# An 8-core two-layer decoder kernel: second token chunk in slices of contraction rows, half of the last unit's values projected in its own attention, a third buffer for gated outputs

## The chip, the cores and the metric

One Trainium2 chip; the kernel runs on 8 cores, and each core computes one of the 8 sequences of the batch on its own. A core has TensorE (PE; its weight loads are shown as PEld), VectorE (DVE), ScalarE (ACT), GpSimd (POOL), SyncE (SP, here only a DMA queue) and 16 DMA engines. SBUF has 128 partitions; PSUM has 8 banks of 128 x 512 fp32 (`pb0` to `pb7`). TensorE runs at 1.2 or 2.4 GHz; the profile shows the clock it was granted as a share of the full one. The metric is device microseconds of the slowest core. A fall of more than 2% counts as faster, a rise of more than 2% as slower.

## What is computed

Two layers on x (2048 tokens, 2048 channels, per core). Layer 0 is causal softmax attention with a per-head forget gate, 16 heads of 128; layer 1 is differential attention, 8 heads with two q/k maps each and 256-wide values. Cut to what matters:

```python
# layer 0
q, k, v, z, f = split(x @ w_in)
c = cumsum(log_sigmoid(f + b_f))
p = softmax(q @ k.T * scale + c_t - c_s, causal)
x = layer_norm(ALPHA * x + (p @ v * silu(z)) @ w_out)
# layer 1
q, k, v, z = split(x @ w_in)            # two maps (m = 0, 1) of q and k per head
a = softmax(s_0 + bias, causal) - lam * softmax(s_1 + bias, causal)
o = rms_norm(a @ v) * g * (1 - lambda_init)
x = layer_norm(ALPHA * x + (o * silu(z)) @ w_out)
```

Both layers thus project x onto four outputs (q, k, v, z), attend, multiply by the gate z, project with w_out and normalise.

## The kernel before, in words

**Data.** x lies in SBUF transposed (contraction rows on partitions, 16 row blocks `kc`), in two tensors of 1024 tokens; a "token chunk" `tc` is 512 tokens. The weights of q, k, v, z come in tiles of 256 columns, 2048 x 256, through three slots W0 to W2; tile n goes into slot `wslot(n)` (L270). A **unit** u is 256 columns of each of the four outputs, two heads of layer 0 or one of layer 1; each layer has 8 units.

**Interleaving.** A program written by hand gives every engine its instructions in a fixed order; semaphores hold an instruction back until what it reads is there. `merge` (L292) takes the steps of one unit's attention and puts between them the **quanta** of the next unit's projection. A quantum is four matmuls 128x512 (`proj_fm`, L480: q and k) or eight 128x256 (`proj_tm`, L502: v and z). A unit has 128 quanta: 32 each for q, k, v, z. One step of attention is one **tile** of 128 keys by up to 256 queries: the scores (`qk`, L678) into a PSUM bank, on the diagonal a mask or bias added by DVE (L692), the exponential by ACT (L700 in layer 0, L704 in layer 1), and two or three steps later the values (`pv`, L713) into the accumulators `pb4` to `pb7`. A unit has 144 tiles: eight query blocks I of 256, in each the two maps m, in each 2I+2 key tiles. At the end of each (I, m) DVE finishes the accumulators (L740 on in layer 0, L749 on in layer 1). The scores rotate over `pb0` and `pb1`, a quantum's output over `pb2` and `pb3` (`next_pbank`, L469). A q tile is copied out by ACT (L489), k and v by DVE (L491, L515); a z tile takes a tanh on ACT (L518) and then a multiplication on DVE (L519).

**How many quanta go where.** In the attention of units 0 to 5 all 128 quanta of the next unit are laid out: two behind each of the first 12 tiles, the rest evenly. In the attention of unit 6 only 96 quanta of unit 7 are (q, k, v: two behind each of 12 tiles, then 72 over 132 tiles). In the attention of unit 7 follow the 32 quanta of z (24 behind the first 12 tiles, 8 more up to tile 42) and, from tile 64 on, 16 quanta of the output projection (`epi_y`, L879). From tile 42 (`ZEND`) unit 7 rotates its scores over three banks, `pb0` to `pb2`, and all quanta after that go into `pb3`.

**Start.** Unit 0 is projected with nothing beside it. For its first token chunk `first_chunk` (L524) walks over slices of contraction rows (`FIRST`) and multiplies each slice of W and x as it lands, q and k in `pb0` to `pb3` (L531), v in `pb4` to `pb7` (L539). Chunks 1 to 3 go through `proj_fm` and `proj_tm`, one output tile after the other, each over all 16 row blocks. `fproj_block` (L392) projects the forget logits. The loads of x and W are issued on the POOL queue; some wait until an earlier group has landed (`after`).

**Epilogue.** Gated outputs are written to DRAM (`gd`; unit 7's on the ACT queue but for the last). For each block b of 128 tokens `load_g` (L856) brings the gated outputs back transposed, by two DMAs on the SP queue, into one of two buffers `gb`, the halves of a W slot. `epi_y` (L870) multiplies block b with a quarter p4 of w_out and adds the residual (L886); 16 such quanta are done in unit 7's attention already (blocks 0 and 1, p4 0 and 1). `epi_ln` normalises; in layer 0 the new x is cast by ACT (L935) and transposed by a DMA on SP (L936). The load for block b+2 is issued behind the matmuls of block b, ahead of the L936 of block b.

## Time and profile before

| | before |
|---|---|
| median of 3 runs | 3187.19 us |
| lowest, highest | 3002.34, 3239.75 us |
| the profiled execution | 3001.77 us |
| its span on the slowest core (core 3) | 3000.2 us |
| spans of the 8 cores | 2983.4 to 3000.2 us |
| PE busy | 2888.7 us, 96% of the span |
| ACT, DVE busy | 1234.6, 1118.3 us (41%, 37%) |

The profile is of one execution, on core 3. Busy times of PE are modelled from pipelined matmuls, so a stretch of full PE shows its work in its length, and the length of a stretch with known instructions is the better measure. A row of the chain or of the timeline gives start, duration, engine, line, operation, output<-input and count; a bracket behind it gives the idle time before it and what ended it.

### The profile page before, as it was taken

The numbers are of one execution on the slowest core, as the hardware profiler recorded it, in microseconds if no ns is written. First come the engines' busy times: TensorE is split into PE (matmuls) and PEld (weight loads), VectorE is DVE, ScalarE is ACT, GpSimd is POOL, SyncE is SP. The second block draws the span as 40 slices with busy tenths as digits, with TensorE's granted clock in tenths as the row PEclk, the third lists the DMA queues.
The fourth block names the chain that finished last, engine by engine and source line by source line (L and its number), as shares of the span: only waits on it lengthen the run. The fifth ranks groups of instructions, "written<-read, shape, count | busy, mean of one in ns | idle before, by whom it ended". The sixth has DMA issues, their size and how long they took to land.

```text
span 3000.2 us, 62910 instructions; the slowest of 8 cores (2983.4 to 3000.2 us)
## 1 busy us (share of the span) xinstructions
PE 2888.7 (96%) x21254; PEld 1958.7 (65%) x21254; DVE 1118.3 (37%) x2916; ACT 1234.6 (41%) x3162; POOL 166.2 (6%) x332
## 2 busy tenths in 40 slices
PE   6999999999999998899999999999999999997998
PEld 2758585868676767444475858676777767585443
DVE  0222323232323233454414343434444343544555
ACT  0145454545445555533203444434343444445322
POOL 2000000000000000000000000000000000001000
PEclk8999999999999999999999999999999999999999
DMA  9421535242422235388521133332424222124454
GB/s 135 87 50 35 79 68 85 55 76 54 77 52 52 51 79 180 82 242 208 153 43 36 35 54 60 55 59 55 74 51 78 49 50 49 40 67 161 163 190 154
DMA packets 241783, 256.94 MB, mean 86 GB/s; under 512 B 161560, under 2 KB 215360, under 8 KB 222272
## 3 DMA queue, kind: packets, MB, share of 16 engines
q0 software_dynamic: 41712, 180.47, 27.2%
q1 hardware_dynamic: 195952, 70.63, 10.5%
q8 instruction: 179, 2.93, 0.4%
q10 hardware_dynamic: 3808, 1.84, 0.2%
q14 instruction: 132, 1.08, 0.1%
HBM read 256.10 MB, written 82.32 MB: 113 GB/s over the span
## 4 chain that ended last, share of the span: by engine, by line
PE 88%; DMA 3%; issue 3%; DVE 3%; ACT 2%; SPq 0%; POOL 0%; DVEq 0%; ACTq 0%; POOLq 0%
PE pb L502 29%; PE pb L480 27%; PE pb L879 13%; PE pb L713 11%; PE pb L678 8%; DMA W<-gt_d 1%; DMA W<-w_in 1%; DMA H<-x_t 1%; ACT M L700 1%; DVE pb L692 1%; ACT M L704 1%; ACT M L518 0%; DVE M L776 0%; DVE rin L749 0%; DVE M L757 0%
## 5 line engine op out<-in xcount | busy, mean ns | idle before, releaser
L502 PE MATMUL pb<-W,H 128*128 128x256 bf16 x8128 | 1031.6, 273 | 0.0
L480 PE MATMUL pb<-H,W 128*128 128x512 bf16 x4032 | 991.2, 380 | 5.6 <-DMA H<-x_t 5.6
L502 PEld LDWEIGHTS pb<-W,H 128*128 128x128 bf16 x8128 | 792.2, 98 | 88.7 <-issue 0.6
L713 PE MATMUL pb<-H,M 128*128 128x129 bf16 (+1 forms) x4352 | 704.9, 248 | 0.7 <-ACT M L700 0.4
L700 ACT ACTIVATE M<-pb,L 128x256 bf16<-128x256 f32 (+1 forms) x1152 | 501.5, 461 | 461.2 <-PE pb L678 289.3
L678 PE MATMUL pb<-H 128*128 128x256 bf16 (+1 forms) x2304 | 602.8, 267 | 59.8 <-ACT M L704 33.5
L704 ACT ACTIVATE M<-pb 128x256 bf16<-128x256 f32 (+1 forms) x1152 | 404.4, 370 | 588.3 <-PE pb L678 279.7
L480 PEld LDWEIGHTS pb<-H,W 128*128 128x128 bf16 x4032 | 388.8, 98 | 326.1 <-issue 11.2
L713 PEld LDWEIGHTS pb<-H,M 128*128 128x128 bf16 x4352 | 423.7, 98 | 189.1 <-issue 1.7
L879 PE MATMUL pb<-H,W 128*128 128x512 bf16 x2048 | 453.9, 382 | 12.9 <-DMA W<-gt_d 11.8
L879 PEld LDWEIGHTS pb<-H,W 128*128 128x128 bf16 x2048 | 200.4, 98 | 253.4 <-issue 22.5
L678 PEld LDWEIGHTS pb<-H 128*128 128x128 bf16 x2304 | 225.5, 98 | 136.3 <-issue 95.0
L519 DVE SCALAR_TENSOR_TENSOR H<-M,pb 128x512 bf16<-128x512 f32 x128 | 88.0, 688 | 355.9 <-ACT M L518 349.4
L515 DVE CAST H<-pb 128x512 bf16<-128x512 f32 x126 | 87.3, 693 | 277.9 <-PE pb L502 228.2
L692 DVE TENSOR_TENSOR pb<-pb,L 128x128 f32<-128x128 f32 (+1 forms) x368 | 120.2, 342 | 163.8 <-PE pb L678 162.0
L491 DVE CAST H<-pb 128x512 bf16<-128x512 f32 x126 | 87.1, 691 | 206.2 <-PE pb L480 192.8
L489 ACT ACTIVATE H<-pb 128x512 bf16<-128x512 f32 x126 | 74.9, 596 | 154.3 <-PE pb L480 132.5
L692 DVE TENSOR_TENSOR pb<-pb,nmask 128x128 f32<-128x128 f32 x256 | 72.1, 296 | 167.5 <-PE pb L678 166.9
L896 ACT ACTIVATE M<-E 128x512 bf16<-128x512 f32 x96 | 60.2, 627 | 135.4 <-DVE E L886 132.5
L518 ACT ACTIVATE M<-pb 128x512 f32<-128x512 f32 x128 | 76.4, 597 | 84.1 <-PE pb L502 71.3
L740 DVE RECIPROCAL rin<-pb 128x1 f32<-128x1 f32 x256 | 42.3, 165 | 171.3 <-PE pb L713 127.2
L886 DVE SCALAR_TENSOR_TENSOR E<-E,pb 128x512 f32<-128x512 f32 x96 | 64.1, 685 | 106.3 <-PE pb L879 106.0
(96 smaller groups left out, 1016.4 us busy)
## 6 DMA issues: line engine op xcount, KB each, us to landing
W<-w_in POOLq DMA_DIRECT2D x61, 1024.0 KB, 8.5
wob<-w_out POOLq DMA_DIRECT2D x8, 2048.0 KB, 22.6
H<-wob POOLq DMA_DIRECT2D x16, 1024.0 KB, 12.5
...
E<-x POOLq DMA_DIRECT2D x12, 1024.0 KB, 6.2
...
x1d<-E POOLq DMA_DIRECT2D x12, 1024.0 KB, 4.8
```

Of the source, the lines that this page charges most:

```text
L480: ins = e.matmul(pb[bk][:, :], lhsT=W[slot][:, kc, m * 128:(m + 1) * 128], rhs=half_slice(Xn, kc, tc * 512, (tc + 1) * 512), start=(kc == ...
L491: P.op("dve", lambda e, dst=dst, bk=bk: e.tensor_copy(out=dst, in_=pb[bk][:, :]), reads=rPB(bk), writes=rd)
L502: ins = e.matmul(pb[bk][:, bb * 256:(bb + 1) * 256], lhsT=half_slice(Xn, kc, b * 128, (b + 1) * 128), rhs=W[slot][:, kc, :], start=(kc == ...
L515: P.op("dve", lambda e: e.tensor_copy(out=dst, in_=src), reads=rPB(bk), writes=o.rv(2 * bp, 2 * bp + 2))
L518: P.op("act", lambda e: e.activation(out=t, in_=pb[bk][:, :], func=AF.Tanh, scale=0.5), reads=rPB(bk), writes=r_th[bp % 2])
L519: P.op("dve", lambda e: e.scalar_tensor_tensor(out=o.z[:, 2 * bp:2 * bp + 2, :].rearrange("p b c -> p (b c)"), in0=t, scalar=1.0, in1=pb[b ...
L678: P.op("pe", lambda e: e.matmul(pb[bank][:, 0:w], lhsT=o.k[:, m, j * 128:(j + 1) * 128], rhs=o.q[:, m, q0:q0 + w], start=True, stop=True), ...
L692: P.op("dve", lambda e: e.tensor_tensor(out=pb[bank][:, 0:hi], in0=pb[bank][:, 0:hi], in1=add, op=ALU.add), reads=r_add, writes=rPB(bank))
L700: P.op("act", lambda e: e.activation(out=Pt[s][:, 0:w], in_=src, func=AF.Exp, bias=bsel[:, m, j, 2 * I:2 * I + 1], scale=SCALE), reads=rPB ...
L704: P.op("act", lambda e: e.activation(out=Pt[s][:, 0:w], in_=src, func=AF.Exp, scale=SCALE), reads=rPB(bank), writes=r_Pt(s, 0, w))
L713: P.op("pe", lambda e, k=k, out=out, rhs=rhs, i=i: e.matmul(out, lhsT=Pt[s][:, k * 128:(k + 1) * 128], rhs=rhs, start=(j == 0), stop=(j == ...
L879: ins = e.matmul(pb[bk][:, :], lhsT=gb[s][:, kc, :], rhs=half_slice(Wn, kc, p4 * 512, (p4 + 1) * 512), start=(kc == 0), stop=(kc == KC - 1))
```

## The change

1. **Start.** `first_chunk` takes the chunk and its slices as arguments and is called a second time for tokens 512 to 1023, in four slices of four row blocks; the forget logits of blocks 0 to 7 follow both. The loads of chunk 1 wait for one group earlier than before; those of chunks 2 and 3, which waited for nothing, now wait for the load two before them.
2. **Units 6 and 7.** Unit 6's attention gets 80 quanta of unit 7 (24 behind the first 12 tiles, 56 over 132 tiles) and unit 7's the other 48 and the same 16 of the output projection. Unit 7 takes them two behind each of the first 10 tiles and then 44 over the 136 steps that are left, in the order `LAST`. Three banks for the scores from tile 14 (`ZEND`) and one bank for the quanta from step 10.
3. **Epilogue.** A third buffer `gb` in the tile L; the load for block 2 is issued at step 60 of unit 7, and behind block b comes the load for block b+3. To make room the bias load of layer 1 moves from behind block 4 to behind block 14, `gb` 0 and 1 from the slot of v to that of k, layer 1's weights take the slots in rising order, and a scratch tile of layer 1's last unit moves to L. `load_res(2)` moves from step 90 to 112.

```diff
-            return n % 3 if n < 32 else (2, 1, 0)[(n - 32) % 3]
+            return n % 32 % 3
...
-            def first_chunk(o):
-                for k0, k1 in FIRST:
+            def first_chunk(o, tc, slices):
+                t0, b0 = tc * 512, tc * 4
+                for k0, k1 in slices:
...
-                                                   rhs=half_slice(Xn, kc, 0, 512), start=(kc == 0), stop=(kc == KC - 1))
+                                                   rhs=half_slice(Xn, kc, t0, t0 + 512), start=(kc == 0), stop=(kc == KC - 1))
...
-            ZEND = 42
+            ZEND = 14
+            LAST = ((0, 0), (0, 1), (0, 2), (0, 3), (1, 0), (1, 1), (1, 2), (1, 3), (0, 4), (0, 5), (1, 4), (0, 6), (1, 5), (0, 7), (1, 6), (1, 7))
...
-                    first_chunk(o)
+                    first_chunk(o, 0, FIRST)
+                    first_chunk(o, 1, [(k0, k0 + 4) for k0 in range(0, KC, 4)])
...
-                    for tc in range(4):
+                    for b in range(8):
+                        fproj_block(b)
+                    for tc in range(2, 4):
...
+                if u == 7:
+                    for isz, bp in LAST:
+                        yield from proj_tm(wslot(n0 + 2 + isz), o, isz, bp)
+                    return
...
-                merge(attn_unit(6), 146, p7, due(12, 96), early(6))
+                merge(attn_unit(6), 146, p7, due(12, 80), early(6))
...
-                          ZEND + 1: (lambda: pbank.update(of=(3,)),),
-                          90: (lambda: load_res(2),),
+                          10: (lambda: pbank.update(of=(3,)),),
+                          60: (lambda: load_g(2),),
+                          112: (lambda: load_res(2),),
...
-                merge(attn_unit(7), 147, rest(), lambda i: min(2 * i, 24 + max(0, min(8, (i - 12) * 8 // (ZEND - 12)))) + max(0, min(16, (i - 64) * 16 // 76)), events)
+                merge(attn_unit(7), 147, rest(), lambda i: min(64, min(2 * i, 20) + max(0, i - 10) * 44 // 136), events)
...
-            gslot = wslot(32 * li + 30)
+            gslot = wslot(32 * li + 29)
+            glo = 1312 if fox else 1024
...
+            gb.append(L[:, glo:glo + 2048].rearrange("p (k t) -> p k t", k=KC))
...
-                s = b % 2
+                s = b % 3
...
-                    if b + 2 < NB:
-                        load_g(b + 2)
+                    if b + 3 < NB:
+                        load_g(b + 3)
...
-            prev.append([load_x(1, k0, k0 + 4, prev[-2])])
+            prev.append([load_x(1, k0, k0 + 4, prev[-3])])
         for tc in (2, 3):
-            load_x(tc, 0, 8)
-            load_x(tc, 8, 16)
+            for k0 in (0, 8):
+                prev.append([load_x(tc, k0, k0 + 8, prev[-2])])
...
-        l0.epilogue({4: load_bias, 8: load_w, 12: load_w})
+        l0.epilogue({8: load_w, 12: load_w, 14: load_bias})
```

How instructions move, at three places. First PE in unit 0, from the end of the first token chunk (L531 and L539 are the first chunk's matmuls, L392 the forget logits, L480 q and k, L502 v). Before:

```order
L531 MATMUL pb<-H,W 128x512 x8
L539 MATMUL pb<-W,H 128x256 x8
L392 MATMUL pb<-L,H 128x16 x64
L480 MATMUL pb<-H,W 128x512 x64
L502 MATMUL pb<-W,H 128x256 x64
```

Now (the lines have moved by one; the two rows of 16 are one slice of chunk 1, of which there are four):

```order
L532 MATMUL pb<-H,W 128x512 x8
L540 MATMUL pb<-W,H 128x256 x8
L532 MATMUL pb<-H,W 128x512 x16
L540 MATMUL pb<-W,H 128x256 x16
...
L392 MATMUL pb<-L,H 128x16 x128
```

Chunk 1's q, k and v are now computed together, slice by slice, and the forget logits of both chunks stand behind them.

Second PE in unit 7 of layer 0, tiles 23 to 26 (`pb` with its bank number; scores are the rows with `<-H3` alone). Before:

```order
L678 MATMUL pb1<-H3 128x128
L502 MATMUL pb3<-W1,H1 128x256 x8
L713 MATMUL pb6<-H3,M 128x129
L713 MATMUL pb7<-H3,M 128x129
L678 MATMUL pb0<-H3 128x256
...
L678 MATMUL pb1<-H3 128x256
...
L678 MATMUL pb0<-H3 128x256
L502 MATMUL pb3<-W1,H1 128x256 x8
```

Now, tiles 22 to 25 (L687 is the scores, L722 the values):

```order
L687 MATMUL pb1<-H3 128x256
L502 MATMUL pb3<-W0,H1 128x256 x8
L722 MATMUL pb6<-H3,M 128x129
L722 MATMUL pb7<-H3,M 128x129
L687 MATMUL pb2<-H3 128x128
...
L687 MATMUL pb0<-H3 128x256
...
L687 MATMUL pb1<-H3 128x256
L502 MATMUL pb3<-W1,H1 128x256 x8
```

A quantum stands behind every third tile in place of every third or fourth, the scores use three banks, and a v tile (W0) and the z tile after it (W1) go into the same bank `pb3`.

Third the SP queue at the end of layer 0 (L859 and L861 are `load_g`, L727 the last gated output of unit 7, L372 the first of three loads for layer 1, L936 and now L951 the transpose of the new x). Before:

```order
L859 DMA_TRANSPOSE W0<-gd 128x4x128
L861 DMA W0<-gt_d 128x1536
L727 DMA gd<-M 128x2x256
L372 DMA L<-lam_q 128x256
...
L859 DMA_TRANSPOSE W0<-gd 128x4x128
L861 DMA W0<-gt_d 128x1536
L936 DMA_TRANSPOSE H1<-M 128x16x128
```

Now:

```order
L874 DMA_TRANSPOSE W2<-gd 128x4x128
L876 DMA W2<-gt_d 128x1536
L874 DMA_TRANSPOSE L<-gd 128x4x128
L876 DMA L<-gt_d 128x1536
L736 DMA gd<-M 128x2x256
L372 DMA L<-lam_q 128x256
...
L874 DMA_TRANSPOSE W2<-gd 128x4x128
L876 DMA W2<-gt_d 128x1536
L951 DMA_TRANSPOSE H1<-M 128x16x128
```

The load for block 2 now stands ahead of the last gated output of unit 7, and every later load stands one block earlier against PE.

## Rows read from the trace of the kernel before

**Rows 1.** The page, part 1: busy time, share of the span, instructions.
```profile
PE 2888.7 (96%) x21254; PEld 1958.7 (65%) x21254; DVE 1118.3 (37%) x2916; ACT 1234.6 (41%) x3162; POOL 166.2 (6%) x332
```

**Rows 2.** Windows: stretch; length, busy PE, PEld, DVE, ACT, POOL; clock, DMA share, GB/s.
```profile
49.62:82.95 33.33, 27.72 (x256) 16.24 (x257) 3.82 (x8) 1.19 (x2) 3.18 (x6) 0.85 0.99 163
877.79:1021.66 143.87, 142.96 (x1185) 104.13 (x1185) 41.52 (x122) 72.03 (x161) 2.36 (x5) 1.00 0.25 53
1021.66:1139.06 117.40, 116.83 (x929) 79.13 (x929) 36.42 (x115) 64.96 (x153) 3.40 (x7) 1.00 0.29 73
...
1162.09:1183.39 21.30, 16.01 (x152) 12.32 (x150) 7.28 (x26) 13.65 (x33) 0.00 (x0) 1.00 0.46 147
...
1196.29:1238.39 42.10, 35.38 (x292) 22.25 (x293) 11.81 (x44) 30.09 (x77) 0.00 (x0) 1.00 0.03 7
1238.39:1463.75 225.36, 213.55 (x960) 95.12 (x961) 118.66 (x213) 80.08 (x173) 16.52 (x31) 0.97 0.81 215
2373.34:2532.64 159.30, 156.86 (x1187) 114.52 (x1185) 65.86 (x182) 65.75 (x193) 9.83 (x21) 1.00 0.24 47
2532.64:2665.83 133.19, 129.87 (x931) 88.63 (x929) 60.83 (x175) 60.64 (x185) 10.29 (x22) 1.00 0.26 65
...
2689.97:2737.83 47.86, 32.65 (x228) 21.98 (x226) 23.79 (x73) 23.65 (x75) 7.77 (x16) 0.89 0.58 210
2737.83:2782.29 44.46, 40.57 (x292) 26.41 (x293) 19.80 (x63) 26.66 (x85) 3.14 (x7) 1.00 0.16 57
2782.29:2989.70 207.41, 207.36 (x961) 93.82 (x960) 120.30 (x218) 53.68 (x161) 15.90 (x30) 1.00 0.54 179
```

**Rows 3.** Who waited for whom, PE: us in total, times, longest.
```profile
PE pb L678 <- ACT M L704: 33.5, 51, 3.1
...
PE pb L678 <- ACT M L700: 17.6, 46, 0.9
PE pb L879 <- DMA W<-gt_d: 11.8, 3, 5.8
```

**Rows 4.** Timeline of the start: the last slice of chunk 1, forget logits.
```profile
60.76 13.75 PE L480 MATMUL pb<-H,W 128*128 128x512 bf16 x52 [1.60 <-DMA H<-x_t]
...
81.33 1.76 PE L392 MATMUL pb<-L,H 128*128 128x16 bf16 x64
```

**Rows 5.** Chain of waits in order of time: chunk 2 of unit 0.
```profile
83.10 13.83 PE pb L480 x64
96.93 6.99 PE pb L502 x64
```

**Rows 6.** DMA issues by line: count, KB each, median us to landing.
```profile
H<-x_t POOLq DMA_DIRECT2D x4, 1024.0 KB, 23.0
```

**Rows 7.** Timeline, unit 7 of layer 0: quanta, two then three banks.
```profile
1169.08 1.03 PE L502 MATMUL pb<-W,H 128*128 128x256 bf16 x8
...
1171.37 1.03 PE L502 MATMUL pb<-W,H 128*128 128x256 bf16 x8
...
1201.56 1.02 PE L879 MATMUL pb<-H,W 128*128 128x512 bf16 x4
...
1203.68 1.02 PE L879 MATMUL pb<-H,W 128*128 128x512 bf16 x4
```

**Rows 8.** Timeline, unit 7 of layer 0: a z tile leaves its bank.
```profile
1172.50 0.60 ACT L518 ACTIVATE M<-pb 128x512 f32<-128x512 f32 x1 [0.34 <-PE pb L713]
...
1173.21 0.69 DVE L519 SCALAR_TENSOR_TENSOR H<-M,pb 128x512 bf16<-128x512 f32 x1 [1.67 <-ACT M L518]
```

**Rows 9.** Timeline, PE, unit 7 of layer 1: a wait at a block's end.
```profile
2696.11 0.22 PE L678 MATMUL pb<-H 128*128 128x128 bf16 x1 [3.07 <-ACT M L704]
```

**Rows 10.** Timeline, PE, epilogue of layer 0: its two long waits.
```profile
1271.36 113.60 PE L879 MATMUL pb<-H,W 128*128 128x512 bf16 x512 [5.18 <-DMA W<-gt_d]
1390.80 58.36 PE L879 MATMUL pb<-H,W 128*128 128x512 bf16 x256 [5.84 <-DMA W<-gt_d]
```

**Rows 11.** Chain of waits: the load that ended the second wait.
```profile
1372.49 18.06 DMA W<-gt_d
```

More of the change, by code:

```diff
@@ L538, in g @@
                             for kc in range(k0, k1):
-                                ins = e.matmul(pb[4 + b][:, 0:256], lhsT=half_slice(Xn, kc, b * 128, (b + 1) * 128),
+                                ins = e.matmul(pb[4 + b][:, 0:256], lhsT=half_slice(Xn, kc, t0 + b * 128, t0 + (b + 1) * 128),
                                                rhs=W[2][:, kc, :], start=(kc == 0), stop=(kc == KC - 1))
                             return ins
-                        P.op("pe", g, reads=rW(2, k0, k1) + rX(Xn, k0, k1, b * 128, (b + 1) * 128), writes=rPB(4 + b))
+                        P.op("pe", g, reads=rW(2, k0, k1) + rX(Xn, k0, k1, t0 + b * 128, t0 + (b + 1) * 128), writes=rPB(4 + b))
                 for m in range(2):
-                    P.op("act", lambda e, m=m: e.activation(out=o.q[:, m, 0:512], in_=pb[m][:, :], func=AF.Copy), reads=rPB(m), writes=o.rq(m, 0, 512))
-                    P.op("dve", lambda e, m=m: e.tensor_copy(out=o.k[:, m, 0:512], in_=pb[2 + m][:, :]), reads=rPB(2 + m), writes=o.rk(m, 0, 512))
+                    P.op("act", lambda e, m=m: e.activation(out=o.q[:, m, t0:t0 + 512], in_=pb[m][:, :], func=AF.Copy), reads=rPB(m), writes=o.rq(m, t0, t0 + 512))
+                    P.op("dve", lambda e, m=m: e.tensor_copy(out=o.k[:, m, t0:t0 + 512], in_=pb[2 + m][:, :]), reads=rPB(2 + m), writes=o.rk(m, t0, t0 + 512))
                 for b in (3, 0, 1, 2):
-                    P.op("dve", lambda e, b=b: e.tensor_copy(out=o.v4[:, b, :, 0:128], in_=pb[4 + b][:, 0:256].rearrange("p (m c) -> p m c", m=2)),
-                         reads=rPB(4 + b), writes=o.rv(b, b + 1))
+                    P.op("dve", lambda e, b=b: e.tensor_copy(out=o.v4[:, b0 + b, :, 0:128], in_=pb[4 + b][:, 0:256].rearrange("p (m c) -> p m c", m=2)),
+                         reads=rPB(4 + b), writes=o.rv(b0 + b, b0 + b + 1))
             NQ = 128
-            ZEND = 42
+            ZEND = 14
+            LAST = ((0, 0), (0, 1), (0, 2), (0, 3), (1, 0), (1, 1), (1, 2), (1, 3), (0, 4), (0, 5), (1, 4), (0, 6), (1, 5), (0, 7), (1, 6), (1, 7))
             def ones(o):
@@ L647, in attn_unit @@
                     ov = ov_w
-                    r_ov = lambda k0, k1: rW(0, 2 * k0, 2 * k1)
+                    r_ov = lambda k0, k1: rL(k0 * 512, k1 * 512)
                 else:
@@ L845, in units, with part @@
                           17: (lambda: load_g(0), lambda: load_g(1), lambda: load_wo(0), lambda: load_wo(1), lambda: load_wo(2), lambda: load_wo(3)),
-                          ZEND + 1: (lambda: pbank.update(of=(3,)),),
-                          90: (lambda: load_res(2),),
+                          10: (lambda: pbank.update(of=(3,)),),
+                          60: (lambda: load_g(2),),
+                          112: (lambda: load_res(2),),
                           100: (load_lb,)}
-                merge(attn_unit(7), 147, rest(), lambda i: min(2 * i, 24 + max(0, min(8, (i - 12) * 8 // (ZEND - 12)))) + max(0, min(16, (i - 64) * 16 // 76)), events)
+                merge(attn_unit(7), 147, rest(), lambda i: min(64, min(2 * i, 20) + max(0, i - 10) * 44 // 136), events)
                 pbank["of"] = tuple(range(8))
-            gslot = wslot(32 * li + 30)
+            gslot = wslot(32 * li + 29)
+            glo = 1312 if fox else 1024
             gb = [W[gslot][:, 8 * k:8 * k + 8, :].rearrange("p a c -> p (a c)").rearrange("p (k t) -> p k t", k=KC) for k in range(2)]
-            r_gb = [rW(gslot, 8 * k, 8 * k + 8) for k in range(2)]
+            r_gb = [rW(gslot, 8 * k, 8 * k + 8) for k in range(2)] + [rL(glo, glo + 2048)]
+            gb.append(L[:, glo:glo + 2048].rearrange("p (k t) -> p k t", k=KC))
             def load_g(b):
-                s = b % 2
-                lo = 8 * s * 512
+                s = b % 3
+                def part(k0, k1):
+                    if s == 2:
+                        return rL(glo + k0 * 128, glo + k1 * 128)
+                    return [("W%d" % gslot, 8 * s * 512 + k0 * 256, 8 * s * 512 + k1 * 256)]
                 P.dma("sp", "gb%d" % s, lambda e: e.dma_start_transpose(out=gb[s][:, GE:KC, :], in_=gd[b * 128:(b + 1) * 128, GE * 128:D]),
-                      reads=rS("gd", (b // 2) * 8 + GE // 2, (b // 2) * 8 + 8), writes=[("W%d" % gslot, lo + GE * 256, lo + KC * 256)])
+                      reads=rS("gd", (b // 2) * 8 + GE // 2, (b // 2) * 8 + 8), writes=part(GE, KC))
                 P.dma("sp", "gp%d" % s, lambda e: e.dma_start(out=gb[s][:, 0:GE, :], in_=gt_d[b]),
-                      reads=rS("gt_d", 0, GE), writes=[("W%d" % gslot, lo, lo + GE * 256)])
+                      reads=rS("gt_d", 0, GE), writes=part(0, GE))
             def load_res(b):
@@ L870, in epi_y @@
             def epi_y(b, p4):
-                s = b % 2
+                s = b % 3
                 xr = xres[xbuf(b)]
```

4 lines of the change are left out of this document (2 added, 2 removed).

## The prediction

> **What bounds the kernel now.** I read the page first: PE is busy 96% of the span, no other engine over 41% [rows 1]. So a gain can come only where PE waits, or works at the lower clock. Next the windows, one per stage [rows 2]. Units 0 to 5 are full: the last of them in layer 0 takes 143.87 us. The waits of PE have two main parts [rows 3]: 33.5 and 17.6 us of scores (L678) waiting for ACT's exponentials in layers 1 and 0, nearly all in the two stretches of unit 7 that have few quanta, and 11.8 us of the output projection waiting for gated outputs. The start adds a stretch at a mean clock of 0.85 [rows 2]. These are the three places that the change touches.
>
> **Prices.** A chunk's 16 quanta of 128x512 take 13.83 us, 8 of 128x256 take 6.99 [rows 5]: 0.87 us a quantum. A full unit of layer 0 is 128 quanta and 144 tiles in 143.87 us [rows 2], so a tile costs PE (143.87 - 111.4)/144 = 0.226 us; in layer 1, from 159.30 us, 0.333.
>
> **The change, part by part.** The sum is made against the profiled execution's 3001.77 us, which is within 0.02% of the lowest run shown and 5.8% under their median; the forecast is for an execution like it.
>
> *Start.* From the first forget logits at 49.62 to chunk 2 at 82.95 PE needs 33.33 us [rows 2] for one chunk (13.83 + 6.99) and two blocks of logits (2 x 1.76 [rows 4]), 24.3 us at full clock. The rest, 9.0 us, goes with whole output tiles that wait for the last slice (it lands at 60.76 [rows 4]), and with the lower clock. In slices only a quarter of the chunk, 5.2 us, is left after that landing, so PE's own work ends it: gain 9.0. Chunk 2 is then wanted 9 us earlier, at 74. Four loads of 1024 KB asked for together took 23.0 us [rows 6], 5.8 each; the two that chunk 2 needs would land 11.5 us after 60.76, at 72.3, just in time. If they took all 23.0 (83.8), nothing is gained and 0.8 lost. Chunk 1's earlier loads also compete with chunk 0's last slices. I take **-8** (+1 to -9), near the end where the two come first in the queue. The added waits stand on the POOL queue; behind them are only weight loads that wait for PE anyhow.
>
> *Unit 6.* 16 quanta leave: -13.9 us if PE sets the pace. But 56 quanta over 132 tiles makes 36 gaps of two tiles and 20 of three, where 72 made gaps of one and two. Scores rotate over two banks here, so ACT can only be two tiles ahead. Unit 7's thin stretch shows what a gap of three costs then: from 1169.08 to 1171.37, 2.29 us [rows 7], where PE's work is 0.87 + 3 x 0.226 = 1.55. That loses 0.74 x 20 = 14.8 us, all that was saved; with gaps of two, unit 6 before ran at 117.40 us [rows 2], within 1.5 us of its 96 quanta and 144 tiles. The shown gap holds diagonal tiles, which have DVE in the chain, so I take 12 lost: **-2** in layer 0 (+1 to -14). In layer 1 a tile gives the chain 0.11 us more, so half of it, 6: **-8** (+1 to -14).
>
> *Unit 7 of layer 0*, 99.33 us from 1139.06 to 1238.39 [rows 2]. Afterwards: ten tiles with two quanta, 10 x (0.226 + 1.74) = 19.7. Then 40 gaps of three and 4 of four. In three banks a gap of four took 2.12 us, from 1201.56 to 1203.68 [rows 7], against 1.77 of PE work; a gap of three lies between its PE work, 1.55, and 2.12 less a tile, 1.89. I take 1.65, since each tile less gives ACT less to catch up: 40 x 1.65 + 4 x 2.12 = 74.5. Ends of blocks: the stretch with 80 tiles and 16 quanta takes 42.10 us [rows 2], its PE work 32.0, its gaps 0.35 more each (5.6), which leaves 4.5 us for six ends; 13 ends in denser filling, taken at 0.45, are 6. Last the one bank for quanta. A z tile's quantum ends at 1172.40 [rows 7]; tanh starts at 1172.50, the DVE step ends at 1173.90 [rows 8]. The bank is free 2.5 us after the quantum's start, the next quantum is due after 1.65: 0.9 of waiting at four z tiles, and at six v or output tiles, which DVE empties alone in about 0.7, some 0.2: 4.5 us. Sum 104.7, so **+5**; the bounds are PE's work alone, 88.8 (-11), and gaps of 1.89 with twice the ends and waits (+25). On this the Trainium skill (Perfetto Trace Analysis, Optimizing Tensor Performance) says that independent matmul groups should rotate through different PSUM banks, so that emptying one overlaps the next group; by it this part is a loss, and the second rival below is what it would make of the sum.
>
> *Unit 7 of layer 1*, 116.46 us from 2665.83 to 2782.29. Afterwards 10 x (0.333 + 1.74) + 40 x 1.87 + 4 x 2.20 = 104.3 of PE work. The late stretch had three banks and took 44.46 us against 40.6 of work [rows 2], 0.65 for each of six ends: 13 ends, 8.5. The stretch before it took 47.86 us against 24.3 of work, 15.2 of it idle and the rest at a clock of 0.89 [rows 2]; its longest wait, 3.07 us [rows 9], stands at a block's end, where DVE finishes accumulators before it gets to the bias that the scores need. More quanta don't shorten that queue: I keep 4 us of it. Bank 3: 3. Sum 119.8, **+3** (-12, or with the last three terms doubled +19).
>
> *Epilogue of layer 0.* 960 matmuls take 225.36 us, in layer 1 961 take 207.41 [rows 2]: 18 us lost. They are the waits of 11.8 [rows 3] and the half clock behind them: 512 matmuls in 113.60 us and 256 in 58.36 [rows 10], where 0.216 each gives 110.5 and 55.3. With a third buffer each load is asked for when it was, but wanted a block (13.8 us) later. The slowest took 18.06 us [rows 11] and came 5.84 too late [rows 10]; it now has 8 us to spare. The load for block 2 leaves the crowd altogether. **-17** (-7 if only the first wait goes, -18). The bias load moves from block 4 to 14, used a unit of projections later: 0. Layer 1's epilogue already runs at full pace: 0. The slot renumbering frees each slot no later than before: 0. `load_res(2)`, asked for 22 steps later, is still over 30 steps and two blocks ahead of its use: 0.
>
> Sum: -8 - 2 + 5 - 17 - 8 + 3 = -26: 3001.8 - 26 = **2976 us**. All lower ends give 2924, all upper ends 3042.
>
> **Rivals.**
> 1. *The thin stretches fill up completely*: both units run at PE's pace, start and epilogue gain all, 2924; with half of the units' part 2950. For it: waits on ACT are 51 us and three banks come 28 tiles earlier. Against: the measured gap of three in two banks. Chance 0.2.
> 2. *One bank makes it slower.* Every reuse of bank 3 stops PE, the scores behind it come late, ACT runs dry, and the chain has to start again, as at the wait of 3.07 us [rows 9]. Ten reuses a unit, two units: 61 us less the 7 counted, 3030. It decides against the change from 33/20 = 1.65 us a reuse. For it: PE takes its instructions in order, and the row of a z tile. Against: in the thin stretch ACT is busy for 13.65 of 21.30 us and DVE for 7.28 [rows 2]. Chance 0.08. By the skill's rule on banks this rival is the one to expect; the rows bear out the delay, not its size.
> 3. *Gated outputs stay late*: transposes and weights crowd SP and the DMA engines (0.81 busy [rows 2]), only the first wait goes: 2986. Chance 0.12.
> 4. *The slices do nothing*: the wait moves from chunk 1 to chunk 2, whose loads now queue: 2984 to 2985. Chance 0.12.
>
> My own case, 2962 to 2992, has 0.48.
>
> **The numbers.** About 2% (60 us) is what a measurement of this kernel tells from no change. Faster than 2942 needs rival 1 nearly whole: 0.06. Slower than 3062 needs rival 2 at over its price: 0.02. Within: 0.92. The range leaves out the lower half of rival 1 and most of rival 2: 2946 to 3003.
>
> **What would show it.** Chunk 2 should start near 74 us, not 83. Unit 6 should shrink by far less than 14 us in layer 0, with new waits of scores for ACT. Unit 7 should be longer than 99.3 and 116.5, with waits of quanta for L518 and L519. The epilogue of layer 0 should last 208 to 210 us without a wait for gated outputs. Unit 6 shorter by 13 us, or unit 7 under 95, would prove my reading of the banks wrong; a wait of chunk 2 for x, the start.

## The result

| | before | after |
|---|---|---|
| profiled execution | 3001.77 us | 2980.14 us |
| its span on the slowest core (core 3 in both) | 3000.2 us | 2978.6 us |
| spans of the 8 cores | 2983.4 to 3000.2 us | 2969.3 to 2978.6 us |
| executions with no die held up | 3001.8, 3002.3, 3006.8 us | 2980.1, 2980.9, 2981.2 us |
| ratio of the times | 1 | 0.9932, 95% interval 0.9915 to 0.9948 |

The kernel is 0.7% faster, within 2%: 21.6 us between the profiled executions, where 26 were forecast. Executions in which one die was held up at a lower clock occur with either kernel (before's median of 3187 is one of them) and are left out of the ratio.

The windows of the changed kernel, one stretch each, their columns as in [rows 2]: the start from the end of chunk 0 to chunk 2, the last full unit of layer 0, units 6 and 7 and the epilogue of layer 0, then units 6 and 7 and the epilogue of layer 1.

```profile
50.50:80.53 30.03, 27.18 (x257) 16.44 (x257) 4.36 (x11) 1.19 (x2) 2.64 (x5) 0.86 0.97 156
...
877.85:1021.72 143.87, 142.96 (x1185) 104.12 (x1185) 41.52 (x122) 72.03 (x161) 2.37 (x5) 1.00 0.25 53
1021.72:1138.65 116.93, 104.87 (x801) 66.74 (x801) 33.71 (x111) 65.76 (x153) 3.48 (x8) 1.00 0.29 73
1138.65:1239.46 100.81, 91.47 (x864) 73.46 (x864) 33.08 (x116) 62.26 (x152) 4.67 (x9) 0.98 0.41 132
1239.46:1446.66 207.20, 207.20 (x961) 93.92 (x962) 119.42 (x219) 79.97 (x173) 16.53 (x31) 1.00 0.84 225
2515.67:2643.34 127.67, 118.71 (x802) 74.97 (x800) 58.43 (x171) 61.17 (x185) 10.29 (x22) 1.00 0.28 67
2643.34:2760.60 117.26, 104.61 (x865) 81.50 (x864) 58.55 (x178) 58.47 (x184) 12.82 (x26) 1.00 0.35 113
2760.60:2968.00 207.40, 207.38 (x962) 93.83 (x960) 120.90 (x220) 53.69 (x161) 15.90 (x30) 1.00 0.53 176
```

Against [rows 2] core 3 reads: start and units 0 to 5, up to unit 6 of layer 0, 1021.66 before and 1021.72 after, **nothing**; unit 6 117.40 to 116.93, -0.5; unit 7 99.33 to 100.81, +1.5; epilogue 225.36 to 207.20, **-18.2**; unit 6 of layer 1 133.19 to 127.67, -5.5. Its unit 7 ends at 2760.6 us and so takes 117.3 us, +0.8; the rest is the same within 0.2. The sum is -21.6. Of it 13.3 us came off PE's busy time, with the same count of instructions and a mean granted clock on this core of 0.995 instead of 0.992, and 8.3 off its idle time. The page, part 1, answers to [rows 1]:

```profile
PE 2875.4 (97%) x21254; PEld 1955.6 (66%) x21254; DVE 1116.9 (37%) x2918; ACT 1236.1 (41%) x3162; POOL 166.1 (6%) x332
```

Who waited for whom on PE (us in total, times, longest), answering to [rows 3]. L687 are the scores, L713 and L709 the exponentials of layers 1 and 0, L519 and L749 steps of DVE, L894 the output projection:

```profile
PE pb L687 <- ACT M L713: 29.1, 50, 2.2
PE pb L532 <- DMA H<-x_t: 22.7, 5, 11.6
PE pb L687 <- ACT M L709: 16.5, 39, 0.9
PE pb L687 <- DVE H L519: 3.8, 2, 2.1
PE pb L502 <- DVE rin L749: 3.3, 4, 1.0
PE pb L502 <- DVE rin L758: 2.2, 3, 0.8
PE pb L894 <- DVE E L901: 2.1, 4, 0.9
```

The 11.8 us for gated outputs are gone altogether. The waits for exponentials shrank little: they moved, from unit 7 into unit 6. The view cut to unit 7 of layer 0, before and now:

```profile
PE pb L678 <- ACT M L700: 11.7, 31, 0.9
```
```profile
PE pb L687 <- ACT M L709: 1.4, 6, 0.3
```

In unit 6 of layer 0 there were none before; now they are the largest, and the view cut to that unit shows it:

```profile
PE pb L687 <- ACT M L709: 10.0, 20, 0.9
PE pb L687 <- DVE M L750: 1.9, 2, 1.0
```

Twenty waits, and there are 20 gaps of three tiles. Of the two waits of scores for L519 one is new; the other stood before too, at the first score of layer 1:

```profile
PE pb L678 <- DVE H L519: 1.7, 1, 1.7
```

Where the start's gain went is seen on PE's timeline. Before, chunk 0's last matmuls:

```profile
47.27 1.63 PE L539 MATMUL pb<-W,H 128*128 128x256 bf16 x8
```

Now:

```profile
44.69 3.38 PE L532 MATMUL pb<-H,W 128*128 128x512 bf16 x8 [3.97 <-DMA H<-x_t]
49.46 1.03 PE L540 MATMUL pb<-W,H 128*128 128x256 bf16 x8 [1.39 <-DMA W<-w_in]
52.67 6.51 PE L532 MATMUL pb<-H,W 128*128 128x512 bf16 x16 [2.18 <-DMA H<-x_t]
...
71.17 3.62 PE L532 MATMUL pb<-H,W 128*128 128x512 bf16 x16
...
80.53 14.91 PE L480 MATMUL pb<-H,W 128*128 128x512 bf16 x64
...
103.89 13.97 PE L480 MATMUL pb<-H,W 128*128 128x512 bf16 x64
...
158.18 0.27 PE L687 MATMUL pb<-H 128*128 128x256 bf16 x1 [2.06 <-DVE H L519]
```

The slices do work as meant: only the first of chunk 1 waits, the others follow at PE's pace. But chunk 0's last slices land late, chunk 1's first one too; its 16 matmuls take 6.51 us, the fourth slice's 3.62. The windows of the waits before it and of the slice itself give the clock: busy 1.36 of 3.54 us, then a mean of 0.54, mostly the lower of the two levels. The third window is the beginning of chunk 2.

```profile
49.46:53.00 3.54, 1.36 (x9) 0.81 (x10) 1.42 (x4) 0.00 (x0) 0.57 (x2) 0.82 0.88 135
52.67:59.02 6.35, 6.35 (x16) 2.21 (x17) 0.00 (x0) 0.00 (x0) 1.05 (x2) 0.54 0.94 168
80.53:83.00 2.47, 2.47 (x14) 0.92 (x11) 0.00 (x0) 0.00 (x0) 0.00 (x0) 0.61 1.01 212
```

Chunk 2 starts at 80.5, not 74. Chunk 0 ends at 50.5 instead of 48.9, 1.6 us later; the first slice then waits 2.2 and takes 2.9 longer than the fourth: 6.7 us, which is all that is missing. Behind that, chunk 2 runs partly at the lower clock on this core: its 64 matmuls of q and k take 14.91 us, chunk 3's 13.97. And at 158.18 the first score of all waits 2.06 us for the DVE step of unit 0's last z tile. Before, the same score started at 157.44 with no wait, while that step was still to come:

```profile
157.44 0.27 PE L678 MATMUL pb<-H 128*128 128x256 bf16 x1
```
```profile
158.83 0.69 DVE L519 SCALAR_TENSOR_TENSOR H<-M,pb 128x512 bf16<-128x512 f32 x1 [3.13 <-ACT M L518]
```

That z tile lay in another bank then. Chunk 1 no longer takes six tiles from the rotation `next_pbank` over four banks, which shifts all later tiles of unit 0 by two.

One core is not the chip, and the time is that of the slowest. The same marks on all 8 cores, read from the trace of each (us; mean, then the latest or longest core; "6+7" is units 6 and 7 together, mean):

| kernel | chunk 2 starts | first score | 6+7, layer 0 | epilogue, layer 0 | 6+7, layer 1 | span |
|---|---|---|---|---|---|---|
| before | 80.4, 84.3 | 154.8, 158.6 | 215.3 | 219.0, 226.6 | 250.4 | 2990.9, 3000.2 |
| after | 75.3, 80.5 | 152.3, 158.2 | 216.8 | 207.6, 208.3 | 245.1 | 2973.7, 2978.6 |
| e1_rotation | 75.8, 79.7 | 150.4, 154.0 | 216.5 | 208.2, 208.2 | 244.8 | 2970.6, 2974.4 |
| e2_chain | 72.2, 75.0 | 149.6, 153.4 | 217.3 | 207.4, 207.5 | 245.2 | 2971.0, 2975.2 |
| e3_two_gated | 76.1, 79.8 | 153.1, 157.0 | 217.1 | 215.4, 221.9 | 245.4 | 2982.4, 2990.7 |
| e4_two_banks | 75.4, 79.5 | 152.2, 156.3 | 238.2 | 207.4, 207.5 | 259.3 | 3008.0, 3011.8 |
| e5_split96 | 75.5, 79.2 | 152.4, 155.9 | 215.4 | 207.4, 207.5 | 246.1 | 2972.4, 2976.1 |
| e6_old_start | 79.6, 82.9 | 154.1, 157.3 | 216.7 | 209.6, 211.9 | 246.2 | 2978.3, 2984.4 |
| e7_old_loads | 72.3, 75.3 | 149.9, 153.7 | 217.1 | 207.4, 207.5 | 245.3 | 2971.4, 2975.9 |
| e8_both | 73.0, 78.8 | 147.9, 153.8 | 216.5 | 208.2, 208.2 | 244.8 | 2968.1, 2973.8 |
| e10_third_bank | 73.3, 77.5 | 148.5, 152.5 | 209.4 | 207.3, 207.4 | 244.4 | 2958.8, 2962.4 |

In the mean of the cores chunk 2 does start 5.0 us earlier; the first score 2.5; on the latest core 0.4 is left. The epilogue gained 11.4 in the mean and 18.3 on the longest. The slowest core of before was one with a late start and the longest epilogue; the slowest of after is simply the one with the latest start.

### The profile page after: what moved, and what is told of

Read it like the earlier page. It is cut to its first block, busy times and chain, and to the rows that moved or that the text cites. A ratio compares the mean times of both kernels' runs of the same rounds, so it can differ in the third digit from the quotient of the medians.

```text
span 2978.6 us, 62935 instructions; the slowest of 8 cores (2969.3 to 2978.6 us)
## 1 busy us (share of the span) xinstructions
PE 2875.4 (97%) x21254; PEld 1955.6 (66%) x21254; DVE 1116.9 (37%) x2918; ACT 1236.1 (41%) x3162; POOL 166.1 (6%) x332
## 4 chain that ended last, share of the span: by engine, by line
PE 91%; issue 3%; DVE 2%; ACT 2%; DMA 2%; POOL 0%; DVEq 0%; ACTq 0%; POOLq 0%
PE pb L502 29%; PE pb L480 27%; PE pb L894 15%; PE pb L722 11%; PE pb L687 8%; DMA W<-w_in 1%; DVE pb L701 1%; ACT M L709 1%; ACT M L713 1%; PE pb L532 1%; DMA H<-x_t 0%; ACT M L518 0%; DVE rin L758 0%; DVE M L785 0%; PE pb L540 0%
## 5 line engine op out<-in xcount | busy, mean ns | idle before, releaser
L502 PE MATMUL pb<-W,H 128*128 128x256 bf16 x8064 | 1024.6, 273 | 5.8 <-DVE rin L749 3.3
L480 PE MATMUL pb<-H,W 128*128 128x512 bf16 x3968 | 974.4, 379 | 0.0
L502 PEld LDWEIGHTS pb<-W,H 128*128 128x128 bf16 x8064 | 784.7, 98 | 95.3 <-issue 8.4
L722 PE MATMUL pb<-H,M 128*128 128x129 bf16 (+1 forms) x4352 | 698.0, 247 | 0.0
L709 ACT ACTIVATE M<-pb,L 128x256 bf16<-128x256 f32 (+1 forms) x1152 | 502.5, 461 | 466.3 <-PE pb L687 293.6
L687 PE MATMUL pb<-H 128*128 128x256 bf16 (+1 forms) x2304 | 599.0, 267 | 57.1 <-ACT M L713 29.1
L713 ACT ACTIVATE M<-pb 128x256 bf16<-128x256 f32 (+1 forms) x1152 | 404.7, 370 | 587.4 <-PE pb L687 275.8
L480 PEld LDWEIGHTS pb<-H,W 128*128 128x128 bf16 x3968 | 382.3, 98 | 310.7 <-issue 1.3
L722 PEld LDWEIGHTS pb<-H,M 128*128 128x128 bf16 x4352 | 422.5, 98 | 187.1 <-issue 0.2
L894 PE MATMUL pb<-H,W 128*128 128x512 bf16 x1408 | 311.0, 379 | 4.2 <-DVE E L901 2.1
L687 PEld LDWEIGHTS pb<-H 128*128 128x128 bf16 x2304 | 225.1, 98 | 127.6 <-issue 90.8
L894 PEld LDWEIGHTS pb<-H,W 128*128 128x128 bf16 x1408 | 136.9, 98 | 164.5 <-issue 5.8
L519 DVE SCALAR_TENSOR_TENSOR H<-M,pb 128x512 bf16<-128x512 f32 x128 | 87.9, 688 | 348.8 <-ACT M L518 346.0
L515 DVE CAST H<-pb 128x512 bf16<-128x512 f32 x124 | 85.9, 693 | 264.8 <-PE pb L502 215.7
L894 PE MATMUL pb<-H,L 128*128 128x512 bf16 x640 | 139.8, 379 | 0.0
L489 ACT ACTIVATE H<-pb 128x512 bf16<-128x512 f32 x124 | 73.8, 597 | 125.8 <-PE pb L480 104.3
L894 PEld LDWEIGHTS pb<-H,L 128*128 128x128 bf16 x640 | 62.6, 98 | 75.5
L518 ACT ACTIVATE M<-pb 128x512 f32<-128x512 f32 x128 | 76.4, 597 | 79.7 <-PE pb L502 72.0
```

Of the source, the lines that this page charges most:

```text
L480: ins = e.matmul(pb[bk][:, :], lhsT=W[slot][:, kc, m * 128:(m + 1) * 128], rhs=half_slice(Xn, kc, tc * 512, (tc + 1) * 512), start=(kc == ...
L502: ins = e.matmul(pb[bk][:, bb * 256:(bb + 1) * 256], lhsT=half_slice(Xn, kc, b * 128, (b + 1) * 128), rhs=W[slot][:, kc, :], start=(kc == ...
L515: P.op("dve", lambda e: e.tensor_copy(out=dst, in_=src), reads=rPB(bk), writes=o.rv(2 * bp, 2 * bp + 2))
L518: P.op("act", lambda e: e.activation(out=t, in_=pb[bk][:, :], func=AF.Tanh, scale=0.5), reads=rPB(bk), writes=r_th[bp % 2])
L519: P.op("dve", lambda e: e.scalar_tensor_tensor(out=o.z[:, 2 * bp:2 * bp + 2, :].rearrange("p b c -> p (b c)"), in0=t, scalar=1.0, in1=pb[b ...
L687: P.op("pe", lambda e: e.matmul(pb[bank][:, 0:w], lhsT=o.k[:, m, j * 128:(j + 1) * 128], rhs=o.q[:, m, q0:q0 + w], start=True, stop=True), ...
```

## Experiments

All are edits of the changed kernel. In each, two or more theories were priced ahead. The ratio of the changed kernel to the one before lies between 0.9915 and 0.9948; the intervals of e1, e2 and e5 to e9 overlap that, so their run times alone don't tell them from it, and what they show rests on the stages. e3, with two buffers, and e10 lie clear of it.

**The rotation of the banks** (e1_rotation).

```diff
-            pbank = {"n": 0, "of": (0, 1, 2, 3) if fox else tuple(range(8))}
+            pbank = {"n": 2 if fox else 0, "of": (0, 1, 2, 3) if fox else tuple(range(8))}
```

> The changed kernel with one number changed: the rotation of the four projection banks of layer 0 starts two banks further on, so that the last z tile of unit 0 again lies in bank 2 or 3 and not in the bank of the first score. Theory (the start's remaining lead of 1.5 to 2.4 us is used up by the first score's wait of 2.06 us for that tile): the wait goes, the last projection of unit 0 runs into the first score, unit 6 of layer 0 starts near 1019.7 us instead of 1021.72, and the run takes 2978 to 2979 us against the changed kernel's 2980 to 2981. Rival (unit 0's attention is paced by something else, its bias or its exponentials, so the lead is lost a little later): unit 6 of layer 0 still starts at 1021.5 to 1022, the run takes 2980 to 2981.

Measured: 2975.2 to 2978.7 us in five runs, median 2976.16, ratio 0.9922 (0.9909 to 0.9936). On core 3 the last projection runs into the score, here on PE's timeline, and no wait stands there:

```profile
152.80 1.15 PE L502 MATMUL pb<-W,H 128*128 128x256 bf16 x9
153.78 0.27 PE L687 MATMUL pb<-H 128*128 128x256 bf16 x1
```

From chunk 2 to the first score it is 74.6 us in the mean instead of 77.0 (before 74.4). The theory holds; the spans are 3.1 us shorter in the mean. That is more than the wait: in the changed kernel the first matmuls behind it ran at the lower clock on five of the eight cores, here on none. Core 1 and core 3 of the changed kernel:

```profile
150.09 3.57 PE L480 MATMUL pb<-H,W 128*128 128x512 bf16 x8
```
```profile
158.31 1.89 PE L480 MATMUL pb<-H,W 128*128 128x512 bf16 x8
```

**The release of chunk 1's loads** (e2_chain).

```diff
-            prev.append([load_x(1, k0, k0 + 4, prev[-3])])
+            prev.append([load_x(1, k0, k0 + 4, prev[-2])])
```

> The changed kernel with the old release of chunk 1's four token loads: each waits for the slice before the one before it, as before the change, not for one slice earlier; chunks 2 and 3 stay chained. Theory (loads released a slice early take bandwidth from chunk 0's last slices, and that cost 1.6 us at chunk 0's end, 2.2 us of waiting and part of the 3.0 us at half clock): chunk 0 ends near 48.9 us again (50.5 in the changed kernel), chunk 2 starts at 77.5 to 79 us instead of 80.5, unit 6 of layer 0 starts 1.5 to 3 us earlier, 2977 to 2979 us. Rival (the DMA engines are full all the time, so the order of the loads only moves the wait): chunk 0 ends earlier but chunk 1's slices come as much later, chunk 2 starts within 0.7 us of 80.5, 2980 to 2981 us.

Measured: 2976.8 to 2977.6 us in five runs, ratio 0.9924 (0.9911 to 0.9938). Chunk 2 starts at 72.2 us in the mean, 3.1 earlier, on the latest core at 75.0, 5.5 earlier. On core 3 it starts at 74.48, where the forecast had it. Its timeline shows what the first slice costs behind a single wait:

```profile
49.58 3.61 PE L532 MATMUL pb<-H,W 128*128 128x512 bf16 x16 [1.53 <-DMA H<-x_t]
...
74.48 5.69 PE L480 MATMUL pb<-H,W 128*128 128x512 bf16 x19
```

Loads released a slice early delay those that chunk 0 waits for, as the theory has it; one of the runs below disagrees. The five profiles with the changed release have chunk 2 at 75.3 to 76.1 in the mean, four with slices and the old release (e2, e7, e8, e10) at 72.2 to 73.3, the fifth (e9, cores 0 to 3) at 74.6.

**Old release of all token loads,** slices kept (e7_old_loads): the edit of e2_chain, and chunks 2 and 3 unchained.

```diff
-                prev.append([load_x(tc, k0, k0 + 8, prev[-2])])
+                load_x(tc, k0, k0 + 8)
```

> The changed kernel with the slices of chunk 1, but all token loads released as before the change: chunk 1's four each behind the slice before the one before it, chunks 2 and 3 without a wait. Theory (only the early release of chunk 1's loads hurt; the chain on chunks 2 and 3 is of no weight, because their loads in any case come behind chunk 1's): chunk 2 starts at 71.5 to 73.5 us in the mean of the cores, as with the released chain alone (72.2; 75.3 in the changed kernel), 2975 to 2978 us. Rival (unchained loads of chunks 2 and 3 take bandwidth from chunk 1's last slices): chunk 2 starts at 74 to 77 us, slices 3 and 4 of chunk 1 wait for x_t, 2978 to 2982 us.

Measured: 2977.1 and 2977.5 us, ratio 0.9922 (0.9901 to 0.9944), chunk 2 at 72.3 in the mean. The chain on chunks 2 and 3 is of no weight; the added waits on the POOL queue neither helped nor hurt.

**The start undone** (e6_old_start): the second call of `first_chunk` taken out, `range(1, 4)` for `range(2, 4)`, the forget logits of chunk 1 behind its own projections again, and the old release of all token loads.

> The changed kernel with the start undone: chunk 1 by whole output tiles and all token loads released as before the change. Theory (on the slowest core the start gained nothing, on the mean core 2.5 us at the first score; the wait of the first score for the last z tile belongs to the new start alone): first score at 154.8 us in the mean of the cores (152.3 in the changed kernel) and at 157 to 159 on the slowest, no wait of it for L519; 2979 to 2983 us. Rival (the start is worth what was forecast, and something else on the way to unit 6 grew by it): 2985 to 2989 us.

Measured: 2983.3 to 2986.0 us, ratio 0.9948 (0.993 to 0.9965). By the medians (2985.2 and 2980.9) the new start is worth 4.4 us after all, nearer to the rival. By the stages it is less: the first score comes at 154.1 us in the mean, 1.8 later, as the theory has it, and another 2.0 stand in the epilogue, which I had not priced and which is no part of the start. Core 1's timeline shows the first output tile behind unit 7 waiting for the last accumulators:

```profile
1240.47 13.97 PE L893 MATMUL pb<-H,W 128*128 128x512 bf16 x64 [1.85 <-DVE M L749]
```

Undoing the start turned the rotation back, and the epilogue's first tile fell on an accumulator's bank. Before, 0.97 us were waited there too, for L741. So the six tiles that left the rotation cost the changed kernel 2 us at the first score, where four banks rotate, and save it 1 us against before, 1.9 against this run, at the epilogue, where eight do. Over four banks six tiles are a shift by two, over eight they are not: e1_rotation, two banks further on, waits 0.8 us there.

**Rotation and release together** (e8_both).

> The changed kernel with both small edits: the rotation of the projection banks two further on, and the old release of chunk 1's loads. Theory (they remove different losses, a wait of 2.1 us behind the start and 3.4 us, mean of the cores, in it): first score at 146.5 to 148 us in the mean of the cores (152.3 changed, 150.4 and 149.6 with one edit) and at 150 to 152 on the slowest; 2970 to 2973 us. Rival (the gains overlap, the slowest core stays where it was with one of them): first score of the slowest at 153 to 154, 2975 to 2977 us.

Measured: 2972.9 to 2975.4 us, ratio 0.9911 (0.9896 to 0.9927), between the two expectations. First score at 147.9 in the mean, as expected, 153.8 on the latest core, as the rival has it: that core (0) still meets two waits in a row and the low clock behind them:

```profile
48.01 1.03 PE L540 MATMUL pb<-W,H 128*128 128x256 bf16 x8 [1.66 <-DMA W<-w_in]
50.57 6.51 PE L532 MATMUL pb<-H,W 128*128 128x512 bf16 x16 [1.52 <-DMA H<-x_t]
```

The gains add in the mean at the first score: 4.4 us, where the single edits gave 1.9 and 2.7. By the medians of the runs they give 7 us, the single edits 4.7 and 4.0.

**Rotation set at three places,** with the old release (e9_rotations).

```diff
-            pbank = {"n": 0, "of": (0, 1, 2, 3) if fox else tuple(range(8))}
+            pbank = {"n": 2 if fox else 4, "of": (0, 1, 2, 3) if fox else tuple(range(8))}
...
-                pbank["of"] = tuple(range(8))
+                pbank.update(of=tuple(range(8)), n=7)
```

> The changed kernel with the old release of chunk 1's loads and with the rotation of the projection banks set at three places: layer 0 begins two banks further on, layer 1 four further on, and the first output tile after unit 7 takes bank 0 in both layers, which the quanta and not the accumulators used. Theory (where the rotation stands at a boundary decides whether the first matmul behind it waits for a bank that is still being read; layer 1's first score waits 1.7 us, the first output tiles of layer 0 about 0.8): against the run with the rotation of layer 0 alone (2973 to 2975 us) layer 0's epilogue goes from 208.2 to 207.4 us, units 0 to 5 of layer 1 from 1068.9 to 1067.2; 2970 to 2973 us. Rival (these waits cover one another's place, PE catches up behind them): the two stages stay within 0.3 us, 2973 to 2975 us.

Measured: 2970.3 to 2973.2 us in five runs, and 2998.9 in the one profiled, ratio 0.9918 (0.9891 to 0.9944); in that one cores 4 to 7 lost 8 to 24 us in stretches where cores 0 to 3 lost nothing, so the stages are those of cores 0 to 3. The epilogue of layer 0 takes 207.3 us, units 0 to 5 of layer 1 1067.0 instead of 1068.9: both as the theory says.

**Two buffers for gated outputs** (e3_two_gated): `s = b % 2`, `load_g(b + 2)` and no load for block 2 in unit 7.

> The changed kernel with two buffers for gated outputs again, each block's load asked for two blocks ahead. Theory (the whole 18 us gained in layer 0's epilogue are the waits for gated outputs and the lower clock behind them): the two waits of 5 to 6 us for gt_d come back, the epilogue of layer 0 takes 223 to 227 us instead of 207.2, layer 1's stays, and the run takes 2996 to 2999 us. Rival (a part of the gain came from the thinner crowd of transfers: the load of residual rows 22 steps later, the bias load ten blocks later): the epilogue takes 212 to 218 us, the run 2985 to 2992 us.

Measured: 2992.2 to 3004.8 us in six runs, ratio **0.9998** (0.9985 to 1.0011): without the third buffer nothing of the change's gain in time is left (in the mean of the cores of the profiled execution, 8.5 of 17.2 us are). On the slowest core (7) PE waits in the epilogue:

```profile
PE pb L893 <- DMA W<-gt_d: 4.9, 1, 4.9
PE pb L893 <- DVE lnst L928: 2.8, 1, 2.8
```

The second line names L928, but the matmul that waited needs the load of gt_d too, which landed 0.24 us before it started: it is a wait for gated outputs as well. By time the theory holds. By stage the epilogue is longer by 7.8 us in the mean and up to 14.5, and 3.6 shorter in the mean than before; as the profiled execution is the fastest of the six, it is not shown whether a part came from something else.

**Two banks for scores, two for quanta** in unit 7 (e4_two_banks): `ZEND = 999` and no `pbank.update(of=(3,))`.

> The changed kernel with the scores of unit 7 in two banks and the quanta in two banks from its first to its last tile; order and number of the quanta as changed. Theory (a gap of three tiles costs 2.29 us with two score banks and about 1.65 with three; the one bank for quanta costs some 4 us a unit): 44 gaps at 0.64 more each, less 4, make unit 7 of layer 0 about 24 us longer (125 us instead of 100.8), of layer 1 10 to 20 us longer (127 to 137 instead of 117.3); 3010 to 3025 us. Rival (reuse of the single bank is the larger cost, 1.65 us or more each): unit 7 gets shorter by 5 to 10 us in each layer, 2960 to 2975 us. Between them, no difference: banks do not matter at this density, 2980 us.

Measured: 3013.4 us in the profiled run. Units 6 and 7 take 21.4 us more in layer 0 and 14.2 in layer 1. On core 3 the waits in unit 7 of layer 0 are

```profile
PE pb L687 <- ACT M L709: 23.5, 44, 1.7
PE pb L687 <- DVE pb L701: 1.9, 1, 1.9
```

44 waits for 44 gaps. The theory holds, in size too (23.5 us / 44 = 0.53 a gap, priced 0.64). In the changed kernel the same 44 gaps have 1.4 us of such waits.

**The old split,** 96 quanta in unit 6, 32 of z in unit 7, with the early third bank (e5_split96): `due(12, 96)`, `LAST` not used, and 28 instead of 44 quanta over the 136 steps.

> The changed kernel with the old split of the last projection: 96 quanta in unit 6 and the other 32, in their old order, in unit 7; the early third score bank, the single quantum bank and all else as changed. Theory (with a third bank the chain of score, exponential and next score gives a tile every 0.51 us in layer 0, so unit 7 lasts as long as its tiles do, and quanta in it cost little; unit 6 with two banks pays 0.76 us a tile whatever is in it): unit 7 of layer 0 takes 95 to 97 us, of layer 1 107 to 110; units 6 and 7 together take 212 to 214 us in layer 0 (216.8, mean of the cores, in the changed kernel) and 240 to 243 in layer 1 (245.1); 2972 to 2976 us. Rival (quanta are worth the same wherever they are, the third bank is the whole gain): both sums stay within 1.5 us of the changed kernel's, 2978 to 2982 us. Rival 2 (moving quanta out of unit 6 was what helped): 5 to 10 us longer in layer 1, 2985 to 2990 us.

Measured: 2977.7 to 2978.0 us, ratio 0.9925 (0.9903 to 0.9946). Units 6 and 7 take 1.4 us less in layer 0 and 1.0 more in layer 1. The first rival's sums hold: a quantum is worth about the same in either unit, and moving 16 of them did next to nothing. That the third bank is the gain holds for layer 1 alone, where 4.3 of 5.3 us come with the old split too (250.4 before, 246.1 here, 245.1 changed). In layer 0 there is no gain to explain: 215.3 before, 215.4 here, 216.8 changed.

**The third bank in unit 6 as well,** on top of the three rotations (e10_third_bank).

```diff
-                lag = 3 if u == 7 else 2
+                lag = 3 if u >= 6 else 2
...
-                    return I, m, j, t % NPT, i0, 2 * I + 2 - i0, (t % 3 if u == 7 and t >= ZEND else t % 2)
+                    return I, m, j, t % NPT, i0, 2 * I + 2 - i0, (t % 3 if u >= 6 and t >= ZEND else t % 2)
...
-                merge(attn_unit(6), 146, p7, due(12, 80), early(6))
+                ev6 = early(6)
+                ev6[10] = (lambda: pbank.update(of=(3,)),)
+                merge(attn_unit(6), 147, p7, due(12, 80), ev6)
+                pbank["of"] = (2, 3)
```

> The kernel of the run with the rotations, and in unit 6 as well the third score bank from its tile 14 on, all later quanta of the unit in bank 3, and the values a tile later. Theory (two score banks are what holds unit 6: 104.9 us of PE work in 116.9 in layer 0, 118.7 in 127.7 in layer 1; with three PE sets the pace, less about 0.5 us for each of 14 reuses of the one bank): units 6 and 7 together take 210 to 213 us in layer 0 instead of 216.5, and 240 to 243 in layer 1 instead of 245; 2962 to 2967 us. Rival (each reuse of the one bank costs 1 us or more): the sums stay as they are or grow by up to 5 us, 2970 to 2980 us. Rival 2 (the reuses are hidden): 205 and 236 us, 2952 to 2958 us.

Measured: 2963.1 to 2965.9 us in three runs, ratio **0.9877** (0.9859 to 0.9895), the fastest of all. Layer 0's two units fall to 209.4 us, beyond the expected 210 to 213; layer 1's only to 244.4, a miss. Core 3's waits in these units of layer 1:

```profile
PE pb L687 <- ACT M L713: 7.9, 13, 2.2
PE pb L480 <- ACT H L489: 3.4, 2, 2.9
PE pb L502 <- DVE rin L758: 2.2, 3, 0.8
```

Of the changed kernel's 15.3 us for exponentials there 7.9 stay, and quanta now wait for the bank (L489 is ACT's copy of a q tile). What sets these units' pace in layer 1 then was not tried.

## Why the prediction was off, and where it was right

The recorded terms add up to -27, not -26. Measured were -21.6, and so near a total is in part luck: the start fell 8 short, unit 6 gave 4.0 less than forecast in both layers together, unit 7 cost 5.7 less and the epilogue gave 1.2 more.

**The start, -8, is the step that failed.** On the profiled core it brought 0, on the latest core 0.4 at the first score, in the mean 2.5. "PE's own work ends it" is true of three slices out of four; it took the first slice to be there when chunk 0 ended, and chunk 0 to end when it did. The sign named for a failed start, a wait of chunk 2 for x, did not come. What the term left out, with what the runs gave for each:
- The competition of chunk 1's earlier loads with chunk 0's last slices was named and given no price of its own. It costs 3.1 us in the mean (e2_chain; 2.9 over the five and four runs named there, e9 disagreeing), on core 3 6.0 in one execution of each, partly because a late slice also brings the lower clock: on core 3 6.51 - 3.62 = 2.9 us for one slice.
- The wait of the first score, 2.06 us, was not foreseen at all, nor the lower clock behind it, up to 1.7 us on five cores. I listed the queues the change moves work past, not the rotation of banks that it shifts (e1_rotation).
- The lower clock at the beginning of chunk 2, 14.91 - 13.97 = 0.9 us on core 3. No run separates what brings it.
- The start was read on one core. In [rows 4] it is core 3's; the eight cores of before span 76.7 to 84.3 at chunk 2, and the time counts the last of them.

With the first two mended (e8_both) the first score comes 6.9 us earlier than before in the mean and 4.8 on the latest core: -8 was close to what slices can give, for a mean core.

**The fear for chunk 2 was void.** Its loads are now asked for two at a time, and by the view of DMA issues they land after 11.4 us, as the 11.5 of the prediction has it:

```profile
H<-x_t POOLq DMA_DIRECT2D x4, 1024.0 KB, 11.4
```

Asked for together again (e7_old_loads) they take 22.9 us, as in [rows 6]. No wait of chunk 2 for x appears with either. The fourth rival falls by its mechanism; by its number, a start that gains nothing on the slowest core, it was near.

**The epilogue, -17, was right:** -18.2 on the slowest core, the waits gone, 207.4 to 208.3 us on all cores (the table's marks), at or under the 208 to 210 named. No wait shows a price of the load order, which I costed at nothing. The third rival falls. That the same term is 11.4 in the mean shows that its size came from reading the slowest core of before.

**Unit 6, -2 and -8,** came out at -0.5 and -5.5. A gap of three took 2.14 us at one place in layer 0 (quanta at 1117.10 and 1119.24), where 2.29 was read from [rows 7]; 12 of 13.9 us were forecast lost, and 13.4 were. **Unit 7, +5 and +3,** came out at +1.5 and +0.8. The bank's reuse was sized about right: in layer 0 5.9 us against 4.5. The view puts 3.3 us behind L749, but there the step just ahead of it on DVE, three times L519 and once L515, is what had read the bank: 1.0 us at each of four z tiles (priced 0.9) and 0.3 to 0.7 at five v and output tiles (0.2). Less of the rest was lost than I took for ends of blocks and gaps: with 1.4 us of waits for exponentials left, the median gap of three on core 3 is 1.56 us from quantum to quantum, PE's work, where I had 1.65.

**A reading that was wrong:** the 51 us of waits for exponentials [rows 3] are not "nearly all" in the thin stretches of unit 7. Cut to unit 7 the view of before gives 11.7 and 17.5, in all 29 us; nearly all the rest stands in units that the change leaves alone, so the first rival had less to win than its "for it" says.

**One bank for quanta** (the second rival, 61 us for 20 reuses or more) is refuted: 5.9 us in layer 0, and giving the quanta their second bank back, with only two left for the scores, costs 21.4. The Trainium skill (Perfetto Trace Analysis, Optimizing Tensor Performance) advises rotating groups through PSUM banks so that emptying one overlaps the next. The trace agrees that there is a price, 0.3 to 1.0 us at a reuse; here the third bank is worth more to the scores, at 0.53 us for each of 44 gaps. The first rival, complete filling, falls with unit 6: it needs the third bank there too, and even then (e10_third_bank) layer 0 gains 7.4 us and layer 1 0.7.

**Open:** why the cores begin chunk 2 up to 9 us apart, and not in the same order in each execution; which waits bring the lower clock in the start; whether 3.6 us of the epilogue came from something beside the buffers; layer 1 in the last experiment.
